# Rotary halves moved by transfers, and a pooling layer that projects before it averages

**Profiler page.** The page is one execution under the profiler, slowest core; times in us unless marked ns, Lnnn a source line. Parts: engine busy times, 40 slices in busy tenths (PEclk is TensorE's granted clock), DMA queues, the critical chain, the costliest instruction groups (busy, mean ns, idle before and its releaser), DMA issues.

```text
span 2434.2 us, 42600 instructions; the slowest of 8 cores (2430.0 to 2434.8 us)
## 1 busy us (share of the span) xinstructions
PE 2357.5 (97%) x15576; PEld 1488.9 (61%) x15576; DVE 898.7 (37%) x1818; ACT 627.8 (26%) x1468; POOL 290.2 (12%) x512
## 2 busy tenths in 40 slices
PE   7999999999999998999999999989999999989998
PEld 3555655666666665666656665556666666656665
DVE  3222587422242235222432248762224322452224
ACT  4111154311121214212231114432111211151111
POOL 0001143001000100000000013400010001020010
PEclk9999999999999999999999999999999999999999
DMA  7437432444535342444564434354343544324442
GB/s 159 82 65 135 62 45 43 75 75 70 83 62 87 64 76 40 94 70 78 103 150 68 90 60 70 54 71 75 67 68 62 88 71 68 64 49 78 68 72 74
DMA packets 68265, 184.80 MB, mean 76 GB/s; under 512 B 9600, under 2 KB 18112, under 8 KB 67776
## 3 DMA queue, kind: packets, MB, share of 16 engines
q0 software_dynamic: 53424, 157.18, 39.9%
q1 hardware_dynamic: 14640, 24.90, 3.5%
HBM read 329.25 MB, written 11.99 MB: 140 GB/s over the span
## 4 chain that ended last, share of the span: by engine, by line
PE 87%; DVE 7%; issue 3%; ACT 1%; DMA 1%; POOL 0%; DVEq 0%; SPq 0%; ACTq 0%; POOLq 0%
PE ps_gupair L304 69%; PE ps_bk L304 18%; DVE sb_hT L697 2%; DVE sb_rp L764 1%; DVE sb_st L796 1%; DMA sb_wring<-wgu 1%; DMA sb_xs<-xin 0%; DVE sb_xs L705 0%; PE ps_bk L410 0%; DVE sb_xs L670 0%; POOL sb_reg L918 0%; ACT sb_rp L524 0%; DVE sb_rp L760 0%; DVE sb_ovl L746 0%; DVEq L274 0%
## 5 line engine op out<-in xcount | busy, mean ns | idle before, releaser
L304 PE MATMUL ps_gupair<-sb_hT,sb_wring 128*128 128x384 bf16 (+4 forms) x8688 | 1337.3, 317 | 13.7 <-DVE sb_xs L871 5.3
L304 PEld LDWEIGHTS ps_gupair<-sb_hT,sb_wring 128*128 128x128 bf16 x8688 | 851.5, 98 | 494.7 <-issue 27.6
L663 DVE TENSOR_TENSOR sb_ovl<-sb_rp,ps_gupair 128x384 bf16<-128x384 f32 (+4 forms) x528 | 278.7, 528 | 967.9 <-PE ps_gupair L304 962.5
L505 ACT ACTIVATE sb_rp<-ps_gupair 128x384 f32<-128x384 f32 (+4 forms) x528 | 247.6, 470 | 994.8 <-PE ps_gupair L304 994.6
L304 PE MATMUL ps_bk<-sb_ovl,sb_wring 128*128 128x384 bf16 (+4 forms) x2304 | 373.3, 315 | 2.0 <-DVE sb_xs L865 2.0
L304 PE MATMUL ps_gupair<-sb_ovl,sb_wring 128*128 128x384 bf16 (+4 forms) x2304 | 373.3, 315 | 1.1 <-DVE sb_xs L670 0.5
L304 PEld LDWEIGHTS ps_bk<-sb_ovl,sb_wring 128*128 128x128 bf16 x2304 | 225.1, 98 | 127.5 <-issue 3.4
L304 PEld LDWEIGHTS ps_gupair<-sb_ovl,sb_wring 128*128 128x128 bf16 x2304 | 225.2, 98 | 126.3 <-issue 1.7
L899 POOL DMA_DIRECT2D sb_wring<-wgu x176 | 93.2, 531 | 1228.7 <-PE ps_gupair L304 1108.3
L524 ACT ACTIVATE sb_rp<-sb_xs 128x384 f32<-128x384 f32 (+4 forms) x168 | 84.2, 501 | 430.2 <-DVE sb_xs L670 430.2
L697 DVE SCALAR_TENSOR_TENSOR sb_hT<-sb_xs,sb_cst,ps_bk 128x384 bf16<-128x384 f32 (+4 forms) x280 | 146.8, 583 | 25.7 <-ACT ps_bk L534 25.4
(11 more groups left out here) (126 smaller groups left out, 837.4 us busy)
## 6 DMA issues: line engine op xcount, KB each, us to landing
sb_wring<-wgu POOLq DMA_DIRECT2D x176, 512.0 KB, 5.6
sb_wring<-wd POOLq DMA_DIRECT2D x128, 352.0 KB, 5.5
sb_wring<-wmi POOLq DMA_DIRECT2D x46, 256.0 KB, 5.5
sb_wring<-wmo POOLq DMA_DIRECT2D x16, 256.0 KB, 5.0
sb_xs<-xin SPq DMA_DIRECT2D x4, 768.0 KB, 17.8
y_main<-sb_xs SPq DMA_DIRECT2D x8, 384.0 KB, 2.5
sb_xs<-xin SPq DMA_DIRECT2D x4, 400.0 KB, 8.1
sb_xs<-xin SPq DMA_DIRECT2D x1, 1536.0 KB, 9.3
```

Source lines behind the costliest of these rows:

```text
L304: return self.e.matmul(out, lhsT=lhsT, rhs=rhs, start=start, stop=stop)
L505: self.e.activation(out=M.rp[:, sl.i, 0:n], in_=M.bank[ug.i][:, 0:n], func=AF.Silu).then_inc(S.silu.h, S.silu.tick((g.i, f, j, s.idx)))
L663: self.e.tensor_tensor(out=M.aT[:, j, s.c0:s.c1], in0=M.rp[:, sl.i, 0:n], in1=M.bank[uu.i][:, 0:n], op=ALU.mult).then_inc(S.a.h, S.a.tick( ...
```

**Old kernel.**

- three timed runs: 2437.09, 2887.13 (median), 2887.62 us
- the profiled execution, its own time: 2436.8 us
- its span on the slowest core: 2434.8 us (cores 2430.0 to 2434.8)
- PE busy, of the span: 2357.5 us, 97%, 15576 matmuls
- DVE / ACT / POOL busy: 898.7 / 627.8 / 290.2 us
- chain that ended last: PE 87%, DVE 7%, issue 3%
- granted TensorE clock, the core's mean: 0.993
- HBM traffic over the span: 140 GB/s

**Reference program.**

```python
def rope(x, pos):
    ...
    x1, x2 = xf[..., :half], xf[..., half:]          # halves of 32 of a head of 64
    return jnp.concatenate([x1 * cos - x2 * sin, x2 * cos + x1 * sin], axis=-1)

# even layer: 8 query heads, 2 key heads, window 128, a sink in the denominator; and a short convolution
q, k, v, gate_b, gate_c, hc = jnp.split(h @ mix_w_in[i], SPLITS, axis=-1)
q = rope(q.reshape(b, l, N_Q_HEADS, HEAD_DIM), pos)
k = rope(k.reshape(b, l, N_KV_HEADS, HEAD_DIM), pos)
...
mix = jnp.concatenate([att, gate_b * conv], axis=-1) @ mix_w_out[i]

# odd layer: four groups of 256 channels, windows 2, 4, 8, 16
for gi, win in enumerate(POOL_WINDOWS):
    ...
    wsum = cg[:, 1:] - shifted[:, 1:]  # trailing sum over positions t-win+1..t
    outs.append(wsum / cnt[None, :, None] - uf[..., gi * POOL_GC:(gi + 1) * POOL_GC])
p = jnp.stack(outs, axis=2)
z = jnp.einsum("blgc,gce->blge", p, w_group).reshape(b, n_out, D_MODEL)
return z * scale
```

**Change tried.** Two parts. (a) The exchanged projections of queries and keys go (5 of 23 weight tiles). A query tile now holds the first halves of four heads, the next one the second halves; VectorE forms both rotated halves from the two in six operations into a staging tile `rst`, and SyncE's transfers move 32 partitions at a time into `qT` and `kT`. (b) The pooling stage first projects blocks of 128 tokens with tokens on the partitions (`pool_project`, copied by ScalarE into `pq`), then takes running mean minus token by a matmul with a banded matrix, with a second, 15 columns wide, for the block before.

```diff
+PACE = ((2, 1, 2), (4, 1, 2))
+BLOCKS = (((1, 2), (3, 4, 5), (6, 7, 8)), ((1, 2, 3), (4, 5, 6), (7, 8)))
...
-        self.wmi = din("wmi", [23, 128, 1024])
+        self.wmi = din("wmi", [18, 128, 1024])
...
+    def pool_project(self, g, b, hf, t0, si, w, u):
+        ...
+        for i_ in range(2):
+            gi = 2 * hf + i_
+            for kc in range(2):
+                self.wait_ge(S.h, (g.i, 4, si, 2 * gi + kc))
+                i = self.mm(M.bank[u.i][:, 256 * i_:256 * i_ + 256], M.hT[:, 2 * gi + kc, 16 + t0:144 + t0], w.ap[:, 2 * gi + kc], kc == 0, kc == 1)
+        i.then_inc(S.pm.h, S.pm.tick((g.i, b, hf)))
...
+    def pool_z(self, g, s, m, blocks, w, u):
+        ...
+        for b in (blocks[0] - 1,) + blocks:
+            self.wait_ge(S.pp, (g.i, b, m // 4))
+        last = len(blocks) - 1
+        for i_, b in enumerate(blocks):
+            e = 128 * i_ + 128
+            self.mm(bank[:, e - 128:e], M.pq[:, b, o], M.band[:, gi, 0:128], i_ == 0, False)
...
+        for i_ in range(last + 1):
+            b = blocks[i_] - 1
+            c = 144 if b == 0 else 128
+            i = self.mm(bank[:, 128 * i_:128 * i_ + 15], M.pq[:, b, o], M.band[:, gi, c:c + 15], False, i_ == last)
+        i.then_inc(S.z.h, S.z.tick((g.i, s.idx, m)))
...
 # ScalarE
+    def pool_project(self, g, b, hf, t0, si, w, u):
+        ...
+        self.e.copy(out=M.pq[:, b, 512 * hf:512 * hf + 512], in_=M.bank[u.i]).then_inc(S.pp.h, S.pp.tick((g.i, b, hf)))
...
 # VectorE
+    def rope_a(self, g, t, s, u, r0):
+        ...
+        self.e.tensor_tensor(out=M.rp[:, r0.i, 0:n], in0=M.bank[u.i][:, 0:n], in1=M.cosT[:, s.c0:s.c1], op=ALU.mult).then_inc(
...
+    def rope_b(self, g, t, s, ua, ub, r0, r1, st):
+        ...
+        self.wait_ge(S.prj, (g.i, "b", t, s.idx))
+        self.e.tensor_tensor(out=y, in0=b, in1=sin, op=ALU.mult).then_inc(S.rpm.h, S.rpm.tick(key + (1,)))
+        self.wait_ge(S.rpm, key + (1,))
+        self.wait_rel(st)
+        self.e.tensor_tensor(out=M.rst[:, 0, 0:n], in0=x, in1=y, op=ALU.subtract).then_inc(S.rpm.h, S.rpm.tick(key + (2,)))
+        self.wait_ge(S.rpm, key + (2,))
+        self.e.tensor_tensor(out=x, in0=b, in1=cos, op=ALU.mult).then_inc(S.rpm.h, S.rpm.tick(key + (3,)))
+        self.e.tensor_tensor(out=y, in0=a, in1=sin, op=ALU.mult).then_inc(S.rpm.h, S.rpm.tick(key + (4,)))
+        self.wait_ge(S.rpm, key + (4,))
+        self.e.tensor_tensor(out=M.rst[:, 1, 0:n], in0=x, in1=y, op=ALU.add).then_inc(S.rope.h, S.rope.tick(key))
...
 # SyncE
+    def rope_b(self, g, t, s, ua, ub, r0, r1, st):
+        ...
+            for o, h in enumerate(PAIRED[t]):
+                p = 64 * (h // 4) + 32 * i
+                self.e.dma_start(out=M.qT[p:p + 32, h % 4, s.c0:s.c1], in_=M.rst[32 * o:32 * o + 32, i, 0:n]).then_inc(
+                    sem.h, sem.tick(g.i, 16))
...
 # order of the mixer
         def qkv(s):
-            return [rope_unit(8, 9, s)] + [rope_unit(j, 4 + j, msubs[s.idx]) for j in range(4)] + [v_unit(s)]
+            return [k_unit(s)] + [q_unit(t, msubs[s.idx]) for t in range(2)] + [v_unit(s)]
...
 # order of the pooling stage
+        ahead = Feed()
+        ahead.put(*(project(b) for b in (0,) + BLOCKS[g.i][0]))
+        ahead.pop(4)
+        nm.flush()
+        nm.stat(nm.subs[2])
+        ahead.pop()
         for si in range(3):
-            for gi in range(4):
-                means(si, gi)
...
+            if si < 2:
+                ahead.put(*(project(b) for b in BLOCKS[g.i][si + 1]))
+            for m in range(KC):
+                z(si, m)
                 nxt.flush()
                 squares()
...
+                ahead.pop(1)
+                q.pop(PACE[g.i][si])
+            ahead.pop()
+            if si == 0:
+                q.pop()
+        q.pop()
```

More of the change, by code:

```diff
@@ L120, in tensor_reduce, with tensor_tensor_reduce @@
         return self
+    def tensor_tensor_reduce(self, *a, **k):
+        return self
     def reciprocal(self, *a, **k):
@@ L287, in wait_x, with wait_roped @@
             self.wait_ge(self.S.x, (g.i, ni, s.idx, k))
+    def wait_roped(self, g, si):
+        S = self.S
+        for i in range(si + 1):
+            self.wait_ge(S.qmv[0, i], g.i)
+            self.wait_ge(S.qmv[1, i], g.i)
+            self.wait_ge(S.kmv[i], g.i)
     def nothing(self, *a, **k):
@@ L489, in pool_z @@
-    def pool_z(self, g, s, gi, e_, w, pp, u, sampled):
-        M, S, n = self.M, self.S, s.n
         self.wait_rel(u)
         self.wait_w(w)
[L493 to L497, removed]
+        if g.i == 1 and b == 0:
+            self.wait_ge(S.hcar, "in")
@@ new lines, in pool_project @@
+        for i_ in range(2):
[5 more added lines that the diff above has]
+    def pool_z(self, g, s, m, blocks, w, u):
+        M, S = self.M, self.S
+        gi, n, o = m // 2, min(s.c1, g.pend) - s.c0, slice(128 * m, 128 * m + 128)
+        bank = M.bank[u.i]
+        self.wait_rel(u)
+        self.wait_ge(S.bnd, "in")
+        for b in (blocks[0] - 1,) + blocks:
[4 more added lines that the diff above has]
+            self.mm(bank[:, e - 128:e], M.pq[:, b, o], M.band[:, gi, 0:128], i_ == 0, False)
+        if n < s.n:
+            for kc in range(2):
+                self.wait_ge(S.pl, ("spp", 2 * gi + kc))
+                self.mm(bank[:, n:s.n], w.ap[:, 2 * gi + kc, m % 2], M.spp[:, 2 * gi + kc], False, False)
+        for i_ in range(last + 1):
[3 more added lines that the diff above has]
+        i.then_inc(S.z.h, S.z.tick((g.i, s.idx, m)))
@@ L693, in h @@
         if nm.ni == 5:
-            last = min(s.idx + 1, 2)
-            for k_ in range(KC):
-                self.wait_ge(S.pm, (g.i, last, k_))
+            for hf in range(2):
+                self.wait_ge(S.pm, (g.i, BLOCKS[g.i][s.idx][-1], hf))
         self.e.scalar_tensor_tensor(out=M.H(k, s.c0, s.c1), in0=M.X(s, k), scalar=M.cs(C_GAIN + nm.ni * 8 + k), in1=M.bank[u.i][:, 0:s.n],
@@ L711, in rope_cos @@
         self.wait_ge(S.cos, g.i)
-        self.wait_ge(S.prj, (g.i, "a", j, s.idx))
+        self.wait_ge(S.prj, (g.i, "a", t, s.idx))
         self.e.tensor_tensor(out=M.rp[:, r0.i, 0:n], in0=M.bank[u.i][:, 0:n], in1=M.cosT[:, s.c0:s.c1], op=ALU.mult).then_inc(
-            S.rpm.h, S.rpm.tick((g.i, j, s.idx, 0)))
-    def rope_sin(self, g, j, s, u, r0, r1):
+            S.rpm.h, S.rpm.tick((g.i, t, s.idx, 0)))
+    def rope_b(self, g, t, s, ua, ub, r0, r1, st):
         M, S, n = self.M, self.S, s.n
-        dst = M.kT[:, 128 + s.c0:128 + s.c1] if j == 8 else M.qT[:, j, s.c0:s.c1]
+        a, b = M.bank[ua.i][:, 0:n], M.bank[ub.i][:, 0:n]
+        x, y = M.rp[:, r0.i, 0:n], M.rp[:, r1.i, 0:n]
+        cos, sin = M.cosT[:, s.c0:s.c1], M.sinT[:, s.c0:s.c1]
+        key = g.i, t, s.idx
@@ new lines, in rope_b, with rope_k @@
+        self.wait_ge(S.rpm, key + (4,))
+        self.e.tensor_tensor(out=M.rst[:, 1, 0:n], in0=x, in1=y, op=ALU.add).then_inc(S.rope.h, S.rope.tick(key))
+    def rope_k(self, g, s, u, r0, r1, st):
+        M, S, n = self.M, self.S, s.n
+        k, x, y = M.bank[u.i][:, 0:n], M.rp[:, r0.i, 0:n], M.rp[:, r1.i, 0:n]
+        cos, sin = M.cosT[:, s.c0:s.c1], M.sinT[:, s.c0:s.c1]
+        key = g.i, "k", s.idx
+        self.wait_rel(r0)
+        self.wait_rel(r1)
+        self.wait_rel(st)
+        self.wait_ge(S.cos, g.i)
+        self.wait_ge(S.sin, g.i)
+        self.wait_ge(S.prj, (g.i, "k", s.idx))
+        self.e.tensor_tensor(out=x, in0=k, in1=cos, op=ALU.mult).then_inc(S.rpm.h, S.rpm.tick(key + (0,)))
+        self.e.scalar_tensor_tensor(out=y[0:64], in0=k[64:128], scalar=-1.0, in1=sin[64:128], op0=ALU.mult, op1=ALU.mult).then_inc(
+            S.rpm.h, S.rpm.tick(key + (1,)))
+        self.e.tensor_tensor(out=y[64:128], in0=k[0:64], in1=sin[0:64], op=ALU.mult).then_inc(S.rpm.h, S.rpm.tick(key + (2,)))
+        self.wait_ge(S.rpm, key + (2,))
+        self.e.tensor_tensor(out=M.rst[:, 0, 0:n], in0=x, in1=y, op=ALU.add).then_inc(S.rope.h, S.rope.tick(key))
@@ L1005, in cossin, with rope_k @@
         self.e.dma_start(out=M.sinT[:, 0:g.n], in_=M.sind[:, g.lo:g.lo + g.n]).then_inc(S.sin.h, S.sin.tick(g.i, 16))
+    def rope_b(self, g, t, s, ua, ub, r0, r1, st):
+        M, S, n = self.M, self.S, s.n
+        sem = S.qmv[t, s.idx]
+        for i in range(2):
+            if i == 0:
+                self.wait_ge(S.rpm, (g.i, t, s.idx, 2))
+            else:
+                self.wait_ge(S.rope, (g.i, t, s.idx))
+            for o, h in enumerate(PAIRED[t]):
+                p = 64 * (h // 4) + 32 * i
+                self.e.dma_start(out=M.qT[p:p + 32, h % 4, s.c0:s.c1], in_=M.rst[32 * o:32 * o + 32, i, 0:n]).then_inc(
+                    sem.h, sem.tick(g.i, 16))
+    def rope_k(self, g, s, u, r0, r1, st):
+        M, S, n = self.M, self.S, s.n
+        sem = S.kmv[s.idx]
+        self.wait_ge(S.rope, (g.i, "k", s.idx))
+        if g.i == 1:
+            self.wait_ge(S.car, "kT")
+        for o, p in enumerate((0, 64, 32, 96)):
```

(131 more changed lines are left out.)

80 lines of the change are left out of this document (28 added, 52 removed).

**Outcome.** The kernel now needs 1.4% more time.

The changed kernel is slower by a little over 1%: its time is 1.0135 of that of before, 95% interval [1.0121, 1.0149]. Three runs took 2468.64, 2469.66 and 2470.14 us, against 2437.09 and 2438.02 us before; the other runs of both kernels were made in a state in which cores run at a lower clock, and are left out of the ratio. The profiled execution took 2468.64 us, its span is 2467.1 us on the slowest core.

What follows compares the result with a forecast made beforehand. The prediction took TensorE to bound the kernel nearly everywhere, with VectorE close behind in the mixer. Gains of 13 us in the mixers and 24 us in pooling sum to 37 us: 2437 becomes 2400 us, between 2370 and 2428 us.

Steps and rivals of the forecast that it cites:

- Pooling saves 12 us per pass: Pooling stage: without the means and 96 projection matmuls it falls from 43 to about 31 us, 24 us in all.
- the clock, which was to give back a little: Pooling stage: the clock, 0.83 to 0.92 there before, may give back a little; no size was given.
- VectorE keeps its work (15 operations become 16), so the mixer keeps 6 to 7 us of 18 per pass: Mixer: 240 matmuls go, 18 us of TensorE per pass, but VectorE's nearly unchanged work lets through 13 us in all.
- the wait for the staging tile: Mixer: the rotation waits for the transfers that empty one staging tile; named without a size.
- The second pass is like the first: Mixers: 18 us of TensorE off each pass, and a mixer of about 110 us, with no separate figures per pass.
- The strongest way to the other side: Mixer and pooling: VectorE stalls, the clock falls, each pass loses 25 us, 2487 us; slower by over 2% had chance 0.04.

**Why the prediction was wrong.**

It forecast 2400 us, 37 us faster, between 2370 and 2428 us; the kernel came out 32 us slower, and 2469 us lies outside that range. That the change stayed within 2%, the outcome given 0.66, is no credit to the reasoning: the sign was the other one, and a gain of 21 us hid part of a loss of 52.

The main cause is the rotation, not the pooling. With the pooling half of the change alone the kernel took 2416.5 us, 0.9929 [0.9902, 0.9957] of before; by difference the rotation half adds 52 us. Of these, 38 us are the transfers with all that follows from them: with VectorE writing the rotated halves straight into place, and no transfer, the span fell from 2467.1 to 2428.8 us. The other 14 us are what the rotation costs without them, and their cause is shown only in part: VectorE's operations are on the path, for leaving out half of the query rotation as well brought 2408.4 us.

- *Pooling saves 12 us per pass.* Right in the sum: 13.7 and 7.8 us, 21.5 us where 24 were forecast. It rests on errors that did not matter much: the 144 matmuls of 256 columns were busy for 23.0 us where 16 were forecast, and the clock, which was to give back a little, fell to 0.60 in the first stage and 0.54 in the second. In its last part the stage ran at VectorE's pace (8.7 of 10 us busy), which the prediction had as its floor.
- *VectorE keeps its work (15 operations become 16), so the mixer keeps 6 to 7 us of 18 per pass.* This is the step that failed, in two ways. First, the wait for the staging tile was named in the same sentence and got no term of its own in the sum. A query unit needs eight transfers, which SyncE issues one after another at 0.5 to 0.6 us each, and each takes a median of 1.8 us to land. The first sub-block pays for this before attention can start: up to VectorE's first operation on the scores the two mixers took 25.5 and 29.7 us, and 14.9 and 15.6 without transfers. Later, in one round, 11.2 us went by between two units' writes, where an attention step takes 4.8 us. VectorE works in order, so it stood still (5.0 us at once), and TensorE with it: the mixers grew by 21.0 and 31.0 us. Second, equal work per sub-block is not equal work per step. The exchanged projections had given each three VectorE operations 16 matmuls as cover; now a step holds six for the same 16. Even without transfers a query step took 7.5 us instead of 4.8, and the mixers 131.9 and 155.1 us against 133.1 and 142.6 before, with 37 us of matmuls gone (240 at 154 ns). When the first PSUM bank was freed after two operations instead of five, only 3.6 us came back; when half the operations went, 20.4 us did.
- *The second pass is like the first.* The sum took 18 us for each, and 110 us for the mixer of either, which fits the first alone: the second stands from 1470 to 1605 us. The second mixer ends with the attention of the sample sequences, which the prediction passes over. Without transfers the whole remaining loss is in the second mixer, 13.3 us longer than with the old rotation, while the first is 1.8 us shorter; at its end TensorE was busy 4.2 of 10 us at a clock of 0.76, where the kernel before had 7.3 at 1.00. How much of the 13 us is this and how much the longer query steps was not separated.
- *The strongest way to the other side: the six operations and the wait for the staging tile stall VectorE, the clock falls behind pooling too, both passes lose 25 us, 2487 us.* The stall was the mechanism, and its size was close for the mixers (21 and 31 us). The clock did fall in the pooling stages, as this way had it, but the gain there was not lost: pooling kept its 21.5 us. Times over 2% slower were given a chance of 0.04; this way deserved far more, since the eight transfers per unit stood in the diff and the step time in the trace.

Two staging tiles gave back 22 us and transfers of 128 partitions 23 us, so neither the depth nor the number of issues alone explains the 38. What a wider transfer could not shorten is the landing: a median of 1.8 us for 24 KB and 1.9 us for 96 KB on SyncE's queue. The page "DMA: Bandwidth & Descriptors" of the Trainium skill ("Anatomy of one DMA — SWDGE (gpsimd) path") puts a fixed cost of about 2.0 us on a transfer on the GpSimd path, beside a term for its bytes. The two medians agree with a cost that hardly depends on size.

The granted clock made it worse. It was 1.00 through the mixer before; after, with TensorE busy 4.4 of 10 us from 300 us on, it fell to 0.50 between 310 and 320 us, that is the level of 1.2 GHz. How much of the 38 us is clock and how much plain waiting was not separated by a run. As an estimate from two traces, the same 15296 matmuls were busy for 2315.8 us in the changed kernel and for 2305.2 us without transfers, so slower matmuls account for some 11 of the 38 us at most, and waiting for the rest.

**What to carry to other kernels.**

Work that is moved from matmuls to transfers must be timed as a round trip per unit (issues one after another, plus landing). It is to be compared with the step that it has to fit into, and added in full where nothing runs beside it, as ahead of the first scores here; the bytes said little (1.8 us for 24 KB, 1.9 us for 96 KB). Where two engines are both near full, taking matmuls from one gains only what the other lets through: count the second engine's operations per step, not per stage. Ask for each pass what runs there that the others don't have. Two changes in one are best timed apart: here one gained 21 us and the other lost 52.

**What the runs showed of the hardware.**

Transfers inside the core of 32 partitions and of 128 partitions cost nearly the same: mostly 0.51 to 0.60 us against 0.46 to 0.54 us for the issue, and medians of 1.8 and 1.9 us to land. While weights were being loaded (DMA engines busy 0.52 of the time between 350 and 360 us) some issues and landings were much later: one issue of 1.70 us, and 4.5 us from the end of the last issue at 360.48 us to the write that waited for it at 364.94.
